# Four value steps at later places in TensorE's list of a two-block transformer kernel

**Trace summary.** How to read it: one execution, slowest core, us unless ns; L and a number is a source line. 1 busy time by engine, 2 the same in 40 slices (tenths; PEclk the granted TensorE clock), 3 DMA queues, 4 the chain that set the end, 5 groups by cost and what they waited for, 6 DMA issues and landing times.

```text
span 866.8 us, 13456 instructions
## 1 busy us (share of the span) xinstructions
PE 856.8 (99%) x5070; PEld 727.0 (84%) x5070; DVE 673.4 (78%) x1242; ACT 489.5 (56%) x902; POOL 44.1 (5%) x72
## 2 busy tenths in 40 slices
PE   8999999999999999999999999999999999999997
PEld 7888887888888878778888888888888888888885
DVE  4889887868886788888776867887768787677876
ACT  5584375658775775656554445546664565544541
POOL 0105000210001100000000000000000000000000
PEclk9999999999999999999999999999999999999999
DMA  9875526467536761235556466637344456566641
GB/s 319 302 233 158 157 81 191 137 220 219 174 99 228 262 220 46 75 101 182 180 182 231 155 209 207 204 127 245 121 167 147 145 195 205 185 215 218 212 157 49
DMA packets 47772, 155.12 MB, mean 179 GB/s; under 512 B 5500, under 2 KB 10716, under 8 KB 47708
## 3 DMA queue, kind: packets, MB, share of 16 engines
q1 hardware_dynamic: 42432, 141.39, 48.8%
q10 hardware_dynamic: 5276, 12.88, 4.9%
HBM read 152.38 MB, written 1.34 MB: 177 GB/s over the span
## 4 chain that ended last, share of the span: by engine, by line
PE 96%; DVE 1%; ACT 1%; DMA 1%; POOL 0%; issue 0%; SPq 0%; DVEq 0%
PE ps L2135 17%; PE ps L2163 14%; PE ps L790 11%; PE ps L962 9%; PE ps L2143 9%; PE ps L802 6%; PE ps L850 5%; PE ps L861 5%; PE ps L853 5%; PE ps L1051 4%; PE ps L1103 3%; PE ps L1060 3%; PE ps L894 1%; PE ps L1107 1%; PE ps L793 1%; PE ps L794 1%
## 5 line engine op out<-in xcount | busy, mean ns | idle before, releaser
L762 DVE TENSOR_TENSOR wlo<-raw,whi 128x1024 fp32r<-128x1024 f32 (+1 forms) x262 | 311.1, 1216 | 57.2 <-ACT whi L754 56.7
L754 ACT ACTIVATE whi<-raw 128x1024 fp32r<-128x1024 f32 (+1 forms) x262 | 267.9, 1049 | 118.5 <-DMA raw<-in_ws 44.1
L2135 PE MATMUL ps<-t,whi 128*128 128x512 f32 x640 | 156.2, 391 | 0.0
L2135 PEld LDWEIGHTS ps<-t,whi 128*128 128x128 f32 x640 | 117.8, 188 | 22.8
L790 PE MATMUL ps<-t,whi 128*128 128x512 f32 x432 | 109.4, 397 | 0.0
L2163 PE MATMUL ps<-whi,r 128*128 128x512 f32 x352 | 95.4, 391 | 0.0
L790 PEld LDWEIGHTS ps<-t,whi 128*128 128x128 f32 x432 | 78.3, 188 | 17.2 <-issue 2.1
L2143 PEld LDWEIGHTS ps<-t,wlo 128*128 128x128 f32 x640 | 84.8, 191 | 4.7
L2143 PE MATMUL ps<-t,wlo 128*128 128x256 f32 x640 | 86.4, 283 | 0.0
L2163 PEld LDWEIGHTS ps<-whi,r 128*128 128x128 f32 x352 | 64.6, 188 | 12.2
L802 PEld LDWEIGHTS ps<-t,wlo 128*128 128x128 f32 (+1 forms) x472 | 62.6, 189 | 4.2 <-issue 0.3
(11 more groups left out here) (271 smaller groups left out, 1186.2 us busy)
## 6 DMA issues: line engine op xcount, KB each, us to landing
raw<-in_ws SPq DMA_DIRECT2D x251, 512.0 KB, 4.5
vecs<-in_vecs ACTq DMA_DIRECT2D x12, 512.0 KB, 4.7
arena<-in_ws ACTq DMA_DIRECT2D x5, 512.0 KB, 7.7
raw<-in_ws SPq DMA_DIRECT2D x8, 256.0 KB, 4.9
raw<-in_ws SPq DMA_DIRECT2D x4, 416.0 KB, 4.2
tb<-brow ACTq DMA_DIRECT2D x8, 192.0 KB, 4.7
rows<-in_mem SPq DMA_DIRECT2D x4, 256.0 KB, 4.8
x<-in_x SPq DMA_DIRECT2D x1, 1024.0 KB, 7.9
```

Of the source, the lines that this page charges most:

```text
L754: a.i.activation(whi[:, j % NSPLIT, 0:n], raw[:, j % NRAW, 0:n], ACT.Copy).then_inc(*a.sig("hi", u))
L762: d.i.tensor_tensor(wlo[:, j % NSPLIT, 0:n], raw[:, j % NRAW, 0:n], whi[:, j % NSPLIT, 0:n].bitcast(F), ALU.subtract).then_inc(*d.sig("lo" ...
L2135: p.i.matmul(ps[:, b, :], wh[:, k, :], t2[:, k, :], start=k == 0, stop=False)
```

**Starting point.**

| | before |
|---|---|
| time, median of 3 runs (lowest to highest) | 870.66 us (870.48 to 871.68) |
| the profiled execution: its time, its span | 868.63 us, 866.8 us |
| granted TensorE clock, mean | 0.998 |
| busy: TensorE / VectorE / ScalarE | 856.8 / 673.4 / 489.5 us (99 / 78 / 56%) |
| chain that ended last | PE 96%, DVE 1%, ACT 1%, DMA 1% |
| all waits of TensorE for another engine or a DMA that the view of waits lists | 1.1, 1.0, 0.7 and 0.2 us, one each; none of them at a `turn` or `val` |

**Task.**

```python
def causal_attention(q, k, v, scale):      # and dsa, nsa, moba, memory attention alike
    s = einsum('bqhd,bkhd->bhqk', q, k) * scale      # logits     ("log")
    p = softmax(mask(s))                             # mask, exp, scale ("mask", "exp", "mul")
    return einsum('bhqk,bkhd->bqhd', p, v)           # values     ("val")

def even_mixer(h, ...):       # first block, layer 0
    a = dsa_attention(aq, ak, av, iq, ik, iw) * silu(ag)
    r = head_group_norm(retention(q, k, v)) * silu(bg)
    return concatenate([a, r]) @ w_out
# second block, layer 0: nsa_attention (compressed, selected and window branches) and memory attention
# second block, layer 1: moba_attention and memory attention
```

**Modification.** Four `val` steps stand later in TensorE's lists; the lists of the other engines, and all the code, are as before. `val d0` goes past two `chunk` steps and stands just ahead of `val d1`. `val n0` goes past `plow a 1 0` and `turn n3 0` and stands ahead of `log n5`. `val n3` goes past `turn n5 1` and stands ahead of `log n7`. `val g3` goes past `turn g4 0` and stands ahead of `log g5`.

```diff
@@ even, pe
-        clow e_bg 0 1, chunk e_bg 1 1, turn d1 0, turn d1 1, clow e_bg 1 1, val d0, chunk e_bg 2 1, chunk e_bg 3 1, val d1, turn d2 0,
+        clow e_bg 0 1, chunk e_bg 1 1, turn d1 0, turn d1 1, clow e_bg 1 1, chunk e_bg 2 1, chunk e_bg 3 1, val d0, val d1, turn d2 0,
@@ nsa, pe
-        turn n2 0, log n4, proj a 1 0, proj a 0 1, plow a 0 0, proj a 1 1, cmpt 0, turn n2 1, plow a 0 1, val n0, plow a 1 0, turn n3 0,
+        turn n2 0, log n4, proj a 1 0, proj a 0 1, plow a 0 0, proj a 1 1, cmpt 0, turn n2 1, plow a 0 1, plow a 1 0, turn n3 0, val n0,
         log n5, cmpt 1, turn n3 1, proj a 2 0, val n1, plow a 2 0, turn n4 0, log n6, val n2, proj a 2 1, turn n4 1, proj a 3 0,
-        plow a 3 0, plow a 1 1, plow a 2 1, turn n5 0, val n3, turn n5 1, log n7, val n4, proj a 4 0, log n8, val n5, plow a 4 0,
+        plow a 3 0, plow a 1 1, plow a 2 1, turn n5 0, turn n5 1, val n3, log n7, val n4, proj a 4 0, log n8, val n5, plow a 4 0,
@@ moba, pe
-        val g3, turn g4 0, log g5, proj b 0 0, turn g4 1, proj b 1 0, log g6, val g4, plow b 0 0, plow b 1 0, proj b 2 0, plow b 2 0,
+        turn g4 0, val g3, log g5, proj b 0 0, turn g4 1, proj b 1 0, log g6, val g4, plow b 0 0, plow b 1 0, proj b 2 0, plow b 2 0,
```

**Estimate beforehand.** The prediction took TensorE to bound the kernel wherever the change acts. Its terms, 0.6 + 1.05 + 0.85 - 0.15 = 2.35 us slower, gave 873.0 us, between 871.4 and 874.4.

**Outcome.** New time over old: 1.0036, so close to no change.

| | before | after |
|---|---|---|
| time, median (lowest to highest), 22 runs each | 870.50 us (868.29 to 872.70) | 873.49 us (871.62 to 876.29) |
| ratio after to before, 95% interval | | 1.0036 [1.0029, 1.0044] |
| the profiled execution: its time, its span | 868.63 us, 866.8 us | 871.69 us, 869.9 us |
| granted TensorE clock, mean | 0.998 | 0.999 |
| busy: TensorE / VectorE / ScalarE | 856.8 / 673.4 / 489.5 us | 856.6 / 672.6 / 489.0 us |

The account below looks back on a forecast made before the run.

Parts of the forecast that it names:

- A stall of TensorE goes into the end nearly whole: Wherever the change acts: TensorE is busy 99% of the span, so stalls and saved gaps reach the end nearly whole.
- Val d1 must wait for the gating of d0: At val d0 and val d1, sharing bank 7: val d1 starts some 1.9 us after val d0, a loss of 0.6 us.
- Turn n3 0, without val n0 ahead of it, waits for the first half of mul n3: At turn n3 0: due near 347.0, but the first half of mul n3 ends at 348.1, a loss of 1.05 us.
- Turn n5 1, without val n3 ahead of it, waits for ScalarE to empty bank 6: At turn n5 1: due near 361.4, but ScalarE's copy ends at 362.23, a loss of 0.85 us.
- A saved gap between whole-array and part-array work: At val d0 with val d1: a change between whole-array and part-array work costs about 0.34 us, which can be saved.
- Val g3 next to log g5 gains 0.15 us: At val g3 with log g5: a saved gap between whole-array and part-array work, given as 0.15 us.
- Val n0 and val n3 gain nothing: At the NSA values: they end in whole-array matmuls (line 1107), so the log behind them saves no gap.
- The way to the other side: ScalarE and VectorE deliver earlier, the three waits shrink to some tenths, and the saved gaps leave 870.4 us.

**Why the prediction was right.**

The prediction was 873.0 us, in a range from 871.4 to 874.4 us; measured were 873.49 us. The main cause of the slower time is three waits of TensorE for VectorE and ScalarE (0.8, 1.0 and 0.7 us in the trace after), which other work of TensorE had covered in the old order. With the values left at their later places in the list, and the waits taken away by another PSUM bank for val d1 and by projection steps moved ahead of the two turns, the kernel took 870.65 us against 870.57 us before (ratio 0.9997, between 0.9988 and 1.0006).

The losses below are distances between two starts on TensorE's timeline, after less before. The four moves together cost 2.76 us by them, where the forecast had 2.35; the medians differ by 3.0 us, with an interval from 2.5 to 3.8 us.

- **A stall of TensorE goes into the end nearly whole.** Right. The stages that the four moves touch became longer by 2.76 us in the trace and one other stretch by 0.34 us (the last point but one), 3.10 us together, and the span grew by 3.1 us. In the kernel before, TensorE had four waits for another engine or a DMA, 3.0 us in all, so next to nothing behind a stall could take it up.
- **Val d1 must wait for the gating of d0, since both use bank 7; loss 0.6 us.** Right: from turn d1 0 to turn d2 0 TensorE took 0.64 us longer. Val d1 came 1.88 us after val d0, against a forecast of 1.9.
- **Turn n3 0, without val n0 ahead of it, waits for the first half of mul n3; loss 1.05 us.** The mechanism was right, the term too small: from log n4 to proj a 2 0 TensorE took 1.24 us longer. The forecast took the end of the multiply as the start of the turn; in the trace the turn started 0.19 us after that end.
- **Turn n5 1, without val n3 ahead of it, waits for ScalarE to empty bank 6; loss 0.85 us.** Right, a little small: from proj a 2 0 to proj a 4 0 TensorE took 0.96 us longer.
- **A saved gap between whole-array and part-array work of about 0.34 us where d0 meets d1.** The saving came, the agreement is in part luck. With val d1 in another bank, so that it had nothing to wait for, TensorE took 5.15 us from turn d1 0 to turn d2 0, 0.37 us less than before the change; in the changed kernel, with the wait, it took 6.16 us, so the wait cost 1.01 us and the saving brought that down to 0.64 us. But the forecast took its figure from the idle time of the weight loads ahead of a value, 0.36 us at val d1 of the kernel before:

```profile
133.46 0.85 PEld L1103 LDWEIGHTS ps<-pt,arena 128*64 128x64 f32 x16 [0.36 <-issue]
```

  Most of that idle time cost TensorE nothing. Val d1 started 0.55 us after the last pair of projection matmuls, and that pair had started 0.46 us after the pair before it, so 0.09 us were lost ahead of the value. The larger part was lost behind a value: from val d0 to the second pair of matmuls behind it passed 1.59 us, where a value that runs on (half of 1.73 us) and a pair take 1.33 us, so 0.26 us. The two together are near the forecast's figure, at another place than it looked.
- **Val g3 next to log g5 gains 0.15 us.** Half of that: from val g2 to proj b 0 0 TensorE took 0.08 us less. The weight loads show why a `val` next to a `log` is not like two values in a row. In the kernel before, projection, val g3, turn g4 0 and log g5 had three gaps, 0.13 (642.92 + 1.13 = 644.05 to 644.18), 0.17 and 0.17 us; the bracket is the idle time of the weight loads before the group:

```profile
642.92 1.13 PEld L802 LDWEIGHTS ps<-t,wlo 128*128 128x128 f32 x8
644.18 0.42 PEld L1103 LDWEIGHTS ps<-pt,arena 128*64 128x64 f32 x8
644.77 0.42 PEld L1060 LDWEIGHTS ps<-ident,arena 128*128 128x128 f32 x4 [0.17 <-issue]
645.36 0.97 PEld L1051 LDWEIGHTS ps<-arena 64*128 64x128 f32 x16 [0.17 <-issue]
```

  Here are those of the kernel after, at turn g4 0, val g3, log g5 and the projection behind it:

```profile
647.11 0.46 PEld L1060 LDWEIGHTS ps<-ident,arena 128*128 128x128 f32 x4
647.74 0.42 PEld L1103 LDWEIGHTS ps<-pt,arena 128*64 128x64 f32 x8 [0.17 <-issue]
648.37 1.00 PEld L1051 LDWEIGHTS ps<-arena 64*128 64x128 f32 x16 [0.21 <-issue]
649.49 0.53 PEld L962 LDWEIGHTS ps<-whi,r 128*128 128x128 f32 x3
```

  A gap of 0.21 us still stands between the 128 x 64 loads of the value and the 64 x 128 loads of the logits, where the 32 loads of two values ran without one, so three gaps of 0.47 us became two of 0.38 us. The Trainium skill, in "TensorEngine Tiling (Array Packing)", section "Tiling Modes", says that changing the tiling mode, and not just the tile, drains TensorE; the trace agrees, as far as the gap stands at a change between two part-array shapes too.
- **Val n0 and val n3 gain nothing, since an NSA value ends in whole-array matmuls.** Right, as far as the kernel with their waits covered by projection steps tells: its two stages were still 0.34 and 0.05 us longer than before the change, neither shorter. Of the 0.34 us, 0.3 us is what the cover left open at turn n3 0.
- **What the sum left out.** Between turn d2 0 and log n4, far from the moved steps, the changed kernel lost another 0.34 us. A transpose (L921) waited for VectorE to empty its bank; VectorE was late there because it stood behind the split of a weight block that ScalarE had waited for, as the block's DMA transfer landed late:

```profile
146.03 1.06 ACT L754 ACTIVATE whi<-raw 128x1024 fp32r<-128x1024 f32 x1 [2.98 <-DMA raw<-in_ws]
149.00 0.42 PEld L921 LDWEIGHTS ps<-ident,rows 128*128 128x128 f32 x4 [0.57 <-DVE t L932]
```

  The kernel with val n0 and val n3 put back and val d0 still moved has the same steps up to there and lost nothing in that stretch (206.48 against 206.49 us). So as far as these runs tell this belongs to the one profiled execution and not to the change; each kernel has one trace, so it is not shown.
- **The way to the other side,** that the other engines deliver earlier as the order shifts, did not come. The gating of d0 started 1.14 us after val d0 in either kernel, and ScalarE's copy 0.63 us after turn n5 0 (0.64 us before). Mul n3 stayed behind the copy of side 1 of n2 on VectorE, which stayed behind turn n2 1: 1.74 us from that turn to the multiply in either kernel.

A step that comes later does make others later, but it cost little: in the kernel with the waits covered, val d2 waited for ScalarE's copy, which stood behind the late output copy of d1, and the stretch from turn d2 0 to log n4 took 0.16 us longer than before.

**What to carry to other kernels.**

Before a step is moved away on the engine that sets the time, look at what the steps around its old place wait for: work that stands between a producer on another engine and its consumer may be the cover of a wait, as it was at three of the four moves here. Two steps that fill the same PSUM bank do not stand back to back for free, since the time to empty the bank comes between them (1.88 us from the start of one to the next here, which cost 1.01 us to save 0.37 us); give them different banks, or leave a step between them. The Trainium skill has the same in "Perfetto Trace Analysis", section "Optimizing Tensor Performance": independent groups of matmuls should go round the PSUM banks, so that one is emptied while the next is computed. The runs agree: from turn d1 0 to turn d2 0 TensorE took 5.15 us with two banks for the two values and 6.16 us with one.

**What the runs showed of the hardware.**

- Two `val` steps in a row with 128 x 64 weights run on without a gap between them (32 weight loads in 1.73 us); between such a step and a `log` with 64 x 128 weights behind it the weight loads stood idle for 0.21 us. Here the neighbour of the same shape saved 0.37 us, the one of another part-array shape 0.08 us; each was measured at one place.
- From the end of an operation on another engine to the start of the TensorE step that waited for it passed 0.05 us (gating, VectorE), 0.06 us (copy, ScalarE) and 0.19 us (first half of mul n3, VectorE, in the changed kernel and in the one with the waits covered; its end is taken as half of a row that holds two instructions, so this one is less sure).
